# One weight grain of a decoder block loaded as 120 rows and 8 rows

## The chip, the cores and the metric

The kernel runs on the eight cores of one Trainium2 chip. Each core works out 64 of the 512 tokens and brings all the weights into its own on-chip memory; the cores don't talk to each other. The metric is the device time in microseconds of the slowest core.

## The reference, cut to what matters

One layer with model width 1024, 512 tokens, everything in float32:

```python
x = x + 0.5 * swiglu(rmsnorm(x, ffn1_norm), w_gate1, w_up1, w_down1)     # width 2816
p = rmsnorm(x, mix_norm) @ w_in                                          # 1024 x 1536 -> u | v | z
y_a = gelu(u) * (causal W_s, chunks of 128, applied to rmsnorm(gelu(v)) + b_s)
y_b = (mean of the last 2/4/8/16 tokens of z, minus z) @ w_pool * scale
x = x + concat(y_a, y_b) @ w_out                                         # 1024 x 1024
x = x + 0.5 * swiglu(rmsnorm(x, ffn2_norm), w_gate2, w_up2, w_down2)     # width 2816
return rmsnorm(x, final_norm)
```

The weights are six matrices of 1024 x 2816, one of 1024 x 1536 and one of 1024 x 1024, some 80 MB that each core reads once.

## The kernel before, in words

**The stream.** The host cuts the weights into 76 grains of 1 MB, each 128 rows (one for each partition) of 2048 float32, that is 8 KB a row. `plan_stream` gives their order: 22 grains of gate and up columns and 11 of the down projection for the first feed-forward part (grains 0 to 32), 2 each for v, z and u, 4 for the output projection (33 to 42), and again 22 and 11 for the second feed-forward part (43 to 64 and 65 to 75). The last grain, 75, is in `PIECED`: it comes as four pieces of 256 KB with a semaphore each.

**The ring.** `w_raw` has 19 slots (`RING`), and grain n goes to slot n % 19. SyncE issues the loads in stream order (`load`, line 219): from grain 19 on it waits until TensorE has counted `w_used` up to n - 18, which says that the slot's former grain is used up, and then issues one DMA for the grain (line 223), or four for the last one (line 226). Each adds 16 to its semaphore when it has landed: grains that share a slot share the semaphore `w_loaded[n % RING]`. After the first 20 grains SyncE also issues the small loads of the mixer and the final gain. At the very end it waits for the two halves of the result and stores them (line 243).

**TensorE** takes the grains in the same order. `arrived` (line 250) is called ahead of every matmul that reads a grain and waits, at the grain's first block, until the slot's semaphore shows that this grain and all before it in the slot have landed. In the first feed-forward part and the z projection the weights are the stationary operand (lines 284, 297, 383); in the others the activations are, and the weights stream through (lines 307, 340, 366). The second down projection (`down_own`, line 340) takes its grains 65 to 75 at the end of the kernel, eight matmuls for each grain; ahead of its last three grains stand the two transposes of the last hidden blocks (line 329).

**The end.** After the last matmul VectorE adds the result to x (line 519), ScalarE squares it (line 461), TensorE sums the squares (line 448), GpSimd takes the root (line 687), and VectorE and ScalarE scale the two halves of the output.

**Grain 50** is the eighth of the gate and up grains of the second feed-forward part. It goes to slot 12, which grains 12, 31, 50 and 69 use in turn, so its load waits for `w_used` to reach 32.

Of the kernel before, what the change touches and what calls it, by code (L numbers as in the profile page):

```python
# [11 lines left out]
P = 128  # L12
# [17 lines left out]
RING = 19  # L30
# [30 lines left out]
LAST = N_GRAINS - 1  # L61
AT = {what: n for n, what in enumerate(STREAM)}
PIECED = {LAST}


def build_block(nc: bass.Bass, x_t, stream, columns, pool_count, pool_w, spatial_w, spatial_bias, final_gain, out):
    with ExitStack() as ctx:  # L67
        def sb(name, shape, dt=F32):
            return ctx.enter_context(nc.sbuf_tensor(name, shape, dt))

        def sem(name):
            return ctx.enter_context(nc.semaphore(name))

        w_raw = sb("w_raw", [P, RING, GRAIN])
# [68 lines left out]
        w_loaded = [sem(f"w_loaded{s}") for s in range(RING)]  # L143
        piece_loaded = {(n, i): sem(f"piece_loaded{n}_{i}") for n in PIECED for i in range(PIECES)}
        half_set = sem("half_set")
# [65 lines left out]
        def piece(i):  # L211
            return slice(i * BANK, (i + 1) * BANK)
# [4 lines left out]
        @block.sync  # L217
        def _(sp):
            def load(n, pieces=range(PIECES)):
                if n >= RING:  # L220
                    sp.wait_ge(w_used, n - RING + 1)
                if n not in PIECED:
                    sp.dma_start(w_raw[:, n % RING, :], stream[n]).then_inc(w_loaded[n % RING], 16)
                    return
                for i in pieces:
                    sp.dma_start(w_raw[:, n % RING, piece(i)], stream[n, :, piece(i)]).then_inc(piece_loaded[n, i], 16)

            for n in range(MIXER_LOADS):
                load(n)
            sp.dma_start(counts[:, :, :], pool_count).then_inc(counts_loaded, 16)  # L230
            sp.dma_start(w_pool[:, :], pool_w).then_inc(pool_loaded, 16)
            sp.dma_start(w_spatial[:, :], spatial_w).then_inc(spatial_loaded, 16)
            for e in range(2):
                sp.dma_start(bias_bc[e * HEAD_DIM:(e + 1) * HEAD_DIM, :, :],
                             spatial_bias[e:e + 1, :, :].to_broadcast([HEAD_DIM, PAIRS, OWN])).then_inc(
                    bias_loaded[e], 16)
            sp.dma_start(gain_row[:, :], final_gain).then_inc(gain_loaded, 16)
            for n in range(MIXER_LOADS, N_GRAINS):
                load(n)
            for h in range(2):  # L240
                sp.wait_ge(out_ready[h], 1)
                cut = slice(h * 2 * P, (h + 1) * 2 * P)
                sp.dma_start(out[:, cut], x_gained[:, cut]).then_inc(out_stored[h], 16)
            for h in range(2):
                sp.wait_ge(out_stored[h], 16)

        @block.tensor
        def _(pe):
            HALVES = (slice(0, OWN), slice(OWN, P))

            def arrived(n, i):

                if n in PIECED:
                    if i % 4 == 0:
                        pe.wait_ge(piece_loaded[n, i // 4], 16)
                elif i == 0:
                    pe.wait_ge(w_loaded[n % RING],
                               16 * sum(m % RING == n % RING and m not in PIECED for m in range(n + 1)))

            def norm_sum(norm, k):  # L260
                pe.wait_ge(squared, KD * norm + k + 1)
# [11 lines left out]
            def gate_up(b):  # L273
                g = b // 2
                if b % 2 == 0 and g >= 2:
                    pe.wait_ge(hidden_ready, g - 1)
                n = AT["gate_up", 0, b]
                for side in range(2):
                    cut = slice((2 * side + b % 2) * P, (2 * side + b % 2 + 1) * P)
                    for k in range(KD):  # L280
                        arrived(n, KD * side + k)
                        if b == 0 and side == 0:
                            pe.wait_ge(xm_ready, k + 1)
                        last = nc.tensor.matmul(ps[:, GU_BANK[g % 2], cut], block_of(n, KD * side + k),  # L284
                                                xm[:, k, :], start=k == 0, stop=k == KD - 1)
                last.then_inc(w_used, 1)

            def down(j):
                if j >= 2:
                    pe.wait_ge(down_read, j - 1)  # L290
                for b in range(FB):
                    i = j * FB + b
                    n = AT["down", 0, i // BLOCKS]
                    arrived(n, i % BLOCKS)
                    if j == 0 and b % 2 == 0:
                        pe.wait_ge(hidden_ready, b // 2 + 1)
                    last = nc.tensor.matmul(ps[:, DOWN_BANK[j % 2], 0:P], block_of(n, i % BLOCKS),  # L297
                                            hidden[:, b, :], start=b == 0, stop=b == FB - 1)
                    if i % BLOCKS == BLOCKS - 1:
                        last.then_inc(w_used, 1)  # L300
                    elif b == FB - 1:
                        last.then_inc(down_done, 1)
# [8 lines left out]
            def gate_up_own(c):  # L311

                if c >= 2:
                    pe.wait_ge(hown_ready, c - 1)
                width, per = WIDE[c][1], BANK // WIDE[c][1] * 2
                for k in range(KD):
                    n = AT["gate_up", 1, 4 * c + k // per]
                    arrived(n, k % per * 2 * width // P)
                    last = pair(GU_BANK[c % 2], xm[:, k, 0:OWN], n, k % per * 2 * width, width, width,
                                k == 0, k == KD - 1)  # L320
                    if k % per == per - 1:
                        last.then_inc(w_used, 1)
# [39 lines left out]
            for k in range(KD):  # L362
                n, i = AT["v", k // 4], k % 4
# [14 lines left out]
            for c in range(PAIRS):  # L378
                for k in range(KD):
                    i = KD * c + k  # L380
                    n = AT["z", i // BLOCKS]
# [5 lines left out]
            for k in range(KD):  # L387
                n, i = AT["u", k // 4], k % 4
# [26 lines left out]
            for at_g, g in enumerate((2, 3, 0, 1)):  # L415
                pe.wait_ge(*((yb_ready, 1) if g >= 2 else (ya_ready, 1)))
                n = AT["out", g]
# [371 lines left out]
```

## Time and profile before

| | us |
|---|---|
| Median of 3 runs | 258.1 |
| Fastest and slowest of them | 256.62, 284.12 |
| The profiled execution | 258.13 |
| Its span on the slowest core (core 2) | 256.4 |
| TensorE busy with matmuls | 229.4 |
| Share of the 16 DMA engines taken by the queue of SyncE | 93.0% |

The span runs from the first to the last instruction of a core; the execution's own time has 1.7 us around it. The profile's slices are fortieths of the span, 6.4 us each, and the DMA row in them is the mean busy share of the core's 16 DMA engines in tenths. Asked for a shorter stretch, the same view gives slices of a fortieth of that stretch.

### The profile page before, as it was taken

What the parts mean: (1) busy time and instruction counts of PE and PEld (TensorE: products, weight loads), DVE (VectorE), ACT (ScalarE), POOL (GpSimd) and SP (SyncE); (2) the same over time, 40 slices, a digit from 0 to 9 for tenths busy, and PEclk for the clock granted to TensorE, in tenths of its full rate; (3) what the DMA queues carried; (4) which work ended last, traced back from release to release, by engine and by line L of the source; (5) the groups of instructions that cost most, each with busy time, mean ns of one, the idle gap of its engine ahead of it and who ended that gap; (6) DMA issues with size and microseconds to landing.
All of it is one profiled execution on the core that took longest, in us unless ns stands there. A gap on an engine that the chain in (4) does not pass through costs nothing.

```text
span 256.4 us, 3539 instructions; the slowest of 8 cores (253.9 to 256.4 us)
## 1 busy us (share of the span) xinstructions
PE 229.4 (89%) x1592; PEld 168.0 (66%) x1592; DVE 36.1 (14%) x97; ACT 20.4 (8%) x41; POOL 5.8 (2%) x15
## 2 busy tenths in 40 slices
PE   0059999999999999999999999979999999987791
PEld 0059999999999999899999497523333333422220
DVE  0020111110011111212111224220110111100002
ACT  2000000000000000000000220210111011000001
POOL 1001000000010000000000020000000000000000
PEclk9999999999999999999999999999888888888886
DMA  6999999999999999999999999999999999999921
GB/s 139 276 368 340 320 354 339 343 351 343 298 332 335 330 334 344 343 340 345 345 335 348 345 341 355 325 313 335 340 349 337 360 330 349 344 341 349 284 79 41
DMA packets 12707, 81.51 MB, mean 318 GB/s; under 512 B 1554, under 2 KB 2066, under 8 KB 3092
## 3 DMA queue, kind: packets, MB, share of 16 engines
q1 hardware_dynamic: 12260, 80.75, 93.0%
q10 hardware_dynamic: 432, 0.54, 0.9%
q8 instruction: 12, 0.20, 0.3%
q14 instruction: 3, 0.02, 0.1%
HBM read 81.02 MB, written 0.26 MB: 317 GB/s over the span
## 4 chain that ended last, share of the span: by engine, by line
PE 63%; issue 28%; DMA 6%; DVE 1%; ACTq 0%; POOLq 0%; POOL 0%; ACT 0%
PE ps L284 31%; PE ps L297 16%; PE ps L307 7%; DMA x_win<-in_x 6%; PE ps L383 3%; PE ps L366 3%; PE ps L262 1%; PE ps L427 0%; PE ps L357 0%; PE ps L396 0%; DVE xm L513 0%; DVE x_own L656 0%; PE ps L431 0%; PE ps L404 0%; POOLq L67 0%
## 5 line engine op out<-in xcount | busy, mean ns | idle before, releaser
L284 PE MATMUL ps<-xm,w_raw 128*128 128x128 f32 x704 | 82.0, 280 | 15.5 <-DVE xm L522 15.5
L284 PEld LDWEIGHTS ps<-xm,w_raw 128*128 128x128 f32 x704 | 81.3, 197 | 15.8 <-issue 13.9
L307 PE MATMUL ps<-w_raw,xm 128*64 128x512 f32 (+1 forms) x224 | 50.4, 610 | 0.8 <-DVE xm L513 0.8
L297 PE MATMUL ps<-hidden,w_raw 128*128 128x128 f32 x352 | 41.1, 277 | 0.0
L297 PEld LDWEIGHTS ps<-hidden,w_raw 128*128 128x128 f32 x352 | 39.9, 192 | 0.8 <-issue 0.8
L307 PEld LDWEIGHTS ps<-w_raw,xm 128*64 128x64 f32 x224 | 17.0, 151 | 28.5 <-issue 24.6
L340 PE MATMUL ps<-w_raw,hidden 128*64 128x512 f32 x88 | 24.7, 705 | 4.2 <-DMA w_raw<-in_stream 4.0
L340 PEld LDWEIGHTS ps<-w_raw,hidden 128*64 128x64 f32 x88 | 7.1, 154 | 19.9 <-issue 18.6
L513 DVE TENSOR_TENSOR gated<-ps,r_wide 128x256 f32<-128x256 f32 x11 | 4.7, 425 | 57.8 <-PE ps L284 57.7
L478 ACT ACTIVATE gated<-gated 128x256 f32<-128x256 f32 x11 | 4.6, 417 | 77.5 <-DVE gated L513 77.5
L513 DVE TENSOR_TENSOR h_own<-ps,gated 64x512 f32<-64x512 f32 (+1 forms) x6 | 3.9, 648 | 34.5 <-ACT gated L501 34.5
L458 ACT ACTIVATE square<-x_win 128x128 f32<-128x128 f32 (+1 forms) x10 | 3.7, 374 | 52.4 <-DVE x_win L516 39.5
L307 PE MATMUL ps<-w_raw,y_t 128*64 128x512 f32 x32 | 7.7, 597 | 0.0
L501 ACT ACTIVATE gated<-ps,r 64x512 f32<-64x512 f32 (+1 forms) x6 | 3.9, 646 | 45.8 <-PE ps L307 36.1
L383 PE MATMUL ps<-xm,w_raw 128*128 128x80 f32 x64 | 7.4, 276 | 0.0
L366 PE MATMUL ps<-w_raw,xm 128*128 128x512 f32 x16 | 7.3, 602 | 0.0
L383 PEld LDWEIGHTS ps<-xm,w_raw 128*128 128x128 f32 x64 | 7.2, 192 | 0.0
L564 DVE SCALAR_TENSOR_TENSOR scratch<-ps,r_wide 128x128 f32<-128x128 f32 x8 | 2.3, 292 | 33.2 <-PE ps L297 33.2
L687 POOL TENSOR_TENSOR r<-means,minus_half 128x1 f32<-128x1 f32 x4 | 2.2, 550 | 194.4 <-DVE means L534 194.4
L522 DVE TENSOR_SCALAR xm<-x_win,cols 128x128 f32<-128x128 f32 x16 | 4.0, 284 | 16.6 <-DMA cols<-in_columns 13.5
L329 PEld LDWEIGHTS ps<-ident,h_own 64*128 64x128 f32 x22 | 1.9, 147 | 5.4 <-issue 5.4
L513 DVE TENSOR_TENSOR hidden<-ps,gated 128x256 f32<-128x256 f32 x11 | 4.7, 425 | 5.3 <-ACT gated L478 5.3
(67 smaller groups left out, 58.8 us busy)
## 6 DMA issues: line engine op xcount, KB each, us to landing
w_raw<-in_stream SPq DMA_DIRECT2D x75, 1024.0 KB, 33.1
w_raw<-in_stream SPq DMA_DIRECT2D x4, 256.0 KB, 27.0
x_win<-in_x ACTq DMA_DIRECT2D x2, 256.0 KB, 12.2
w_pool<-in_pool SPq DMA_DIRECT2D x1, 256.0 KB, 28.6
w_spatial<-in_spatial SPq DMA_DIRECT2D x1, 256.0 KB, 26.1
out_own<-x_gained SPq DMA_DIRECT2D x2, 128.0 KB, 1.8
counts<-in_count SPq DMA_DIRECT2D x1, 128.0 KB, 31.0
bias_bc<-in_bias SPq DMA_DIRECT2D x2, 64.0 KB, 23.8
```

Source lines behind the costliest of these rows:

```text
L262: last = nc.tensor.matmul(ps[:, SUM_BANK, 0:1], square[:, k, :], ones[:, 0:1], start=k == 0, stop=k == KD - 1)
L284: last = nc.tensor.matmul(ps[:, GU_BANK[g % 2], cut], block_of(n, KD * side + k), xm[:, k, :], start=k == 0, stop=k == KD - 1)
L297: last = nc.tensor.matmul(ps[:, DOWN_BANK[j % 2], 0:P], block_of(n, i % BLOCKS), hidden[:, b, :], start=b == 0, stop=b == FB - 1)
L307: made = nc.tensor.matmul(ps[rows, bank, 0:width], stat, span(n, lo + e * apart, width), start=first, stop=last)
L340: last = nc.tensor.matmul(ps[rows, OUT_BANK, :], hidden[:, b, 0:OWN], span(n, i * BANK, BANK), start=b == 0, stop=b == FB - 1)
L366: last = nc.tensor.matmul(ps[:, V_BANK, :], xm[:, k, :], span(n, i * BANK, BANK), start=k == 0, stop=k == KD - 1)
L383: last = nc.tensor.matmul(ps[:, Z_BANK, c * ZT:(c + 1) * ZT], block_of(n, i % BLOCKS), xm[:, k, P - ZT:], start=k == 0, stop=k == KD - 1)
L458: nc.scalar.activation(square[:, cut, :], x_win[:, cut, :], ACT.Square).then_inc(squared, n)
L478: nc.scalar.activation(silu[:, g % 2, :], gate[:, g % 2, :], ACT.Silu).then_inc(silu_ready, 1)
L501: nc.scalar.activation(gated[OWN:, c % 2, 0:width], ps[0:OWN, GU_BANK[c % 2], 0:width], ACT.Silu, scale=r[0:OWN, 2:3]).then_inc(silu_ready, 1)
L513: return nc.vector.tensor_tensor(dst, a, b, ALU.mult)
L522: return nc.vector.tensor_scalar(dst, a, column, None, ALU.mult)
```

## The change

Grain 50 is named in a new set, `UNEVEN`. Its load is issued as two DMAs, the first of 120 rows and the second of the last 8 rows, into the same slot and on the same semaphore, each adding 16. TensorE's wait in `arrived` counts 32 for that grain, so the wait for grain 50 stands at 16 x (1 + 1 + 2) = 64 where it was 48, and the one for grain 69, the next in the slot, at 80 where it was 64. All other grains are issued and waited for as before. By the words that describe the change, the 120 rows go over 15 DMA engines (8 rows, 64 KB each) and the 8 rows over 8 of them (one row, 8 KB each).

```diff
 PIECED = {LAST}
+
+UNEVEN = {50}
...
             def load(n, pieces=range(PIECES)):
                 if n >= RING:
                     sp.wait_ge(w_used, n - RING + 1)
+                if n in UNEVEN:
+                    for rows in (slice(0, 120), slice(120, P)):
+                        sp.dma_start(w_raw[rows, n % RING, :], stream[n, rows, :]).then_inc(w_loaded[n % RING], 16)
+                    return
                 if n not in PIECED:
                     sp.dma_start(w_raw[:, n % RING, :], stream[n]).then_inc(w_loaded[n % RING], 16)
                     return
...
                 elif i == 0:
                     pe.wait_ge(w_loaded[n % RING],
-                               16 * sum(m % RING == n % RING and m not in PIECED for m in range(n + 1)))
+                               16 * sum(1 + (m in UNEVEN) for m in range(n % RING, n + 1, RING)))
```

## Rows read from the trace of the kernel before

**Rows 1.** Spans of the cores, with the mean granted clock of TensorE.

```profile
core 1: 255.4 us, clock 0.999
core 2: 256.4 us, clock 0.937
core 5: 254.8 us, clock 0.995
core 6: 255.5 us, clock 0.990
```

**Rows 2.** Page, fortieths of the span of core 2, and its main DMA queue.

```profile
DMA  6999999999999999999999999999999999999921
GB/s 139 276 368 340 320 354 339 343 351 343 298 332 335 330 334 344 343 340 345 345 335 348 345 341 355 325 313 335 340 349 337 360 330 349 344 341 349 284 79 41
q1 hardware_dynamic: 12260, 80.75, 93.0%
```

**Rows 3.** Waits of matmuls, core 2, from 200 us: total us, times, longest us.

```profile
PE ps L340 <- DMA w_raw<-in_stream: 4.0, 5, 1.1
```

**Rows 4.** Timeline of TensorE's matmuls, core 2, 229 to 251 us.

```profile
230.52 2.33 PE L340 MATMUL ps<-w_raw,hidden 128*64 128x512 f32 x8 [0.82 <-DMA w_raw<-in_stream]
233.53 2.33 PE L340 MATMUL ps<-w_raw,hidden 128*64 128x512 f32 x8 [0.68 <-DMA w_raw<-in_stream]
236.54 2.33 PE L340 MATMUL ps<-w_raw,hidden 128*64 128x512 f32 x8 [0.67 <-DMA w_raw<-in_stream]
239.59 2.33 PE L340 MATMUL ps<-w_raw,hidden 128*64 128x512 f32 x8 [0.72 <-DMA w_raw<-in_stream]
241.85 0.35 PE L329 MATMUL ps<-ident,h_own 64*128 64x64 f32 x2
243.34 6.90 PE L340 MATMUL ps<-w_raw,hidden 128*64 128x512 f32 x24 [1.14 <-DMA w_raw<-in_stream]
```

**Rows 5.** Timeline of core 2's end: weight load behind a pause, and the first step after.

```profile
245.78 0.25 PEld L340 LDWEIGHTS ps<-w_raw,hidden 128*64 128x64 f32 x4 [1.17 <-issue]
...
250.37 0.75 DVE L519 SCALAR_TENSOR_TENSOR x_own<-ps,half_r,x_own 128x512 f32<-128x512 f32 x1 [7.84 <-PE ps L340]
```

**Rows 6.** Microseconds of core 2; last two columns DMA share of 16 engines, GB/s.

```profile
244.00:245.00 1.00, 1.00 (x8) 0.28 (x4) 0.00 (x0) 0.00 (x0) 0.00 (x0) 0.81 0.54 209
245.00:246.00 1.00, 0.87 (x6) 0.22 (x4) 0.00 (x0) 0.00 (x0) 0.00 (x0) 0.81 0.18 68
246.00:247.00 1.00, 1.00 (x6) 0.33 (x5) 0.00 (x0) 0.00 (x0) 0.00 (x0) 0.81 0.13 49
247.00:248.00 1.00, 1.00 (x8) 0.34 (x6) 0.00 (x0) 0.00 (x0) 0.00 (x0) 0.81 0.06 23
248.00:249.00 1.00, 1.00 (x7) 0.34 (x5) 0.00 (x0) 0.00 (x0) 0.00 (x0) 0.81 0.00 0
```

**Rows 7.** DMA of 240 to 250 us in quarters of a microsecond, cores 2, 5, 6.

```profile
core 2 of [0, 1, 2, 3, 4, 5, 6, 7], span 256.4 us
...
GB/s 254 164 213 229 205 246 188 164 131 262 311 361 410 434 336 377 311 189 188 147 98 74 49 49 49 49 49 49 25 25 33 8 0 0 0 0 0 0 0 0
...
core 5 of [0, 1, 2, 3, 4, 5, 6, 7], span 254.8 us
...
GB/s 238 270 295 229 180 344 360 311 229 205 221 311 262 197 238 139 156 131 107 98 74 74 74 82 74 74 74 25 0 0 0 0 0 0 0 0 0 0 0 0
...
core 6 of [0, 1, 2, 3, 4, 5, 6, 7], span 255.5 us
...
GB/s 279 246 188 213 221 238 131 213 246 344 410 352 361 336 344 295 320 197 164 164 90 98 74 49 33 25 25 25 25 25 25 8 0 0 0 0 0 0 0 0
```

**Rows 8.** The grains' DMAs, core 2: issue times (ns) and time to landing (us).

```profile
L223 SPq DMA_DIRECT2D w_raw<-in_stream x75: 327/2497/8190, 0.8 to 210.5; - x75
...
DMA to landing us min/median/max: 8.7/33.1/37.9
```

## The prediction

> **What bounds the kernel now.** I read the cores first. Core 2 is the slowest with 256.4 us, core 6 stands 0.9 us below it [rows 1]. The page's slices come next: the DMA engines are nine tenths busy or more from the second slice to the thirty-seventh, at 330 to 350 GB/s nearly throughout, and the queue of SyncE alone takes 93.0% of the sixteen engines' span [rows 2]. So the kernel is a stream of weights, and the rest has to fit round it. The waits say where the stream is felt: in core 2, TensorE waits for a grain only five times, all in the second down projection, 4.0 us together [rows 3]. The timeline shows them. The groups of eight matmuls, one grain each, start at 230.52, 233.53, 236.54 and 239.59 us, about 3.02 us apart, while a group takes 2.33 us [rows 4]. There the pace is the grains' pace.
>
> Two of those steps give my unit price. A grain in 3.02 us over sixteen engines means that each engine brings its 64 KB in 3.02 us and one 8 KB row in 0.38 us.
>
> **How the stream ends.** A grain counts as landed when its slowest engine has brought its share. The engines don't end together: in core 2 the busy share is 0.54 in the microsecond from 244, then 0.18, 0.13, 0.06 and 0 [rows 6]. One engine of sixteen is 0.06. The quarters show it more sharply: 49 GB/s is two engines, 25 GB/s one. Core 2 has two alone from 245.5 to 247.0 us and one alone from 247.0 to 247.75 or a little more, 0.75 to 1.0 us [rows 7]. In core 6 one is alone for six quarters with a remnant at either side, about 1.8 us; in core 5 three end almost together [rows 7]. So in the slowest core one engine is last by about 0.9 us, and whatever takes work from exactly this engine brings the last grains forward by as much, until the next one is last.
>
> **The change, part by part.**
>
> - *Removed:* 64 KB from the sixteenth engine, 3.02 us of its time, near two thirds of the stream. Its queue is never empty from there on, by the steady busy share [rows 2], so it would be 3.02 us earlier with every later grain. Of this only the distance to the second last engine is a gain: 0.9 us in core 2, if the sixteenth is the last one. From below it is 0, if another engine is last; from above 1.8 us, core 6's figure [rows 7], since no core that I read has more.
> - *Does the gain reach the end in core 2?* The last 24 matmuls start at 243.34 after a wait for a grain, and there is one more pause of 1.17 us ahead of the weight load at 245.78 [rows 4, 5], which is the grain before the last. From there TensorE has two grains of work, 16 matmuls, until VectorE's addition at 250.37 [rows 5]: 4.6 us without a wait, as long as the four pieces come in behind it. The pieces end their transfer by 248 us [rows 6, 7]. So it is the landing of grain 74 that sets the end, and that too is by the last engine. Move it by 0.9 us and the end moves by 0.9 us: the starts of grain 73, at 243.34, and of the four grains ahead of it wait for landings as well [rows 4] and move with them, the transposes at 241.85 among them, so nothing else comes to be late in their place.
> - *Added:* one row, 8 KB, on each of eight engines, 0.38 us of each. If the second last is one of them, the gain is 0.5 us and not 0.9. I take no deduction, since eight of sixteen is an even chance and the figure is small, and keep 0.4 us for the range.
> - *Added:* one more issue on SyncE. The issues of a whole grain took 0.33 us at least, 2.50 in the median and 8.19 at most [rows 8]. Behind it in SyncE's queue stands the load of grain 51, with all later ones. A grain lands 33.1 us after its issue in the median [rows 8], eleven grains' time at 3.02 us, so even 8.19 us comes out of a store four times as large: 0 on the path. Without that cover it would cost its full length.
> - *The wait:* TensorE now asks for 64 on grain 50 and needs both parts. Queued behind it is everything of TensorE, but in core 2 no matmul waits for a grain between 200 and 230 us, and grain 50's use is earlier still [rows 3, 4]. The second part follows the first within one row's time, 0.38 us, so 0 again.
>
> The sum for core 2 is -0.9 us. The profiled execution took 258.13 us with a span of 256.4; the median of the runs is 258.1, so both give **257.2 us**. Core 6, the next, has 1.8 us to gain itself, core 5 none but stands at 254.8 [rows 1]; none overtakes core 2 at 255.5.
>
> **A rule against it.** The rows show which time an engine ends, and never which engine it is. The Trainium skill, "DMA: Bandwidth & Descriptors", Latency and other measured facts, says that engines 7 and 15 are usually slower than the rest, but puts it (as a guess) to the descriptor rings of the GpSimd path. This kernel issues its loads from SyncE and ScalarE, so by that reason the sixteenth has no lag here, and the time stays 258.1; by the bare observation it is one of the last two, and 257.2 stands. The same page, Rules for kernel authors, advises against splitting a transfer by partitions, as both parts run on the same engines.
>
> **The rivals.**
>
> 1. *Another engine is last.* Then the 64 KB are taken where nobody waits: 258.1 us. For it: the one, two and three engines left at the end differ from core to core [rows 7], which looks more like chance than like one slow engine; against it: core 2 and core 6 both have a single straggler.
> 2. *The last engine is one of the eight that get a row more.* Every grain after 50 then lands 0.38 us later, and the end goes with it: 258.5 us, slower than before. Its place is the landing of grain 74 in core 2, and it decides where the last engine is among those eight; there it can't be outweighed, as relief of the sixteenth does nothing for it.
> 3. *The change doesn't do what it says:* the 120 rows go over fewer engines. Over eight, each brings 15 rows, 5.7 us in place of 3.02, and the eight are 2.7 us behind: 260.8 us at worst. Over five, 24 rows are 9.1 us, 6.1 more, and that alone passes 2%. Nothing in the rows speaks for it, as no load of 120 rows is in them.
>
> **How the numbers follow.** 2% is 5.2 us, about what a measurement of this kernel can tell from no change. One engine's whole share of a grain is 3.02 us, so no case of mine is faster by that much. Chances: forecast 0.45, rival 1 0.32, rival 2 0.16, rival 3 0.04 (0.02 of it beyond 2%), and 0.03 for something else. Faster by over 2% gets 0.02, slower 0.03, within 0.95. For the range: the forecast counted from the fastest run, 256.62 - 0.9 = 255.7, with 0.1 given up, is 255.8 at the low end; rival 2 at 258.5 with 0.3% from run to run, 0.8 us, is 259.3, and I stop at 259.2. Rival 3 is left out. The likeliest case's own range is 256.3 (the 1.8 us of the upper bound) to 258.1.
>
> **What would show it.** Right: in the changed profile the run of 25 GB/s at the end of core 2 is shorter or gone and that of several engines ends together; the starts at 230.52 and after, and the addition at 250.37, all stand 0.5 to 0.9 us earlier; the waits for grains are as many. Rival 1: one engine alone for the same 0.75 to 1.0 us and the same end. Rival 2: alone for 0.4 us longer, and all starts as much later. Rival 3: several engines left behind together at the end, and TensorE waiting for grains well before 230 us. The forecast is wrong if the straggler of core 2 keeps its distance, or if it closes up and the end doesn't move.

## The result, and the profile after

The changed kernel takes 260.3 us (median of 6 runs, 259.12 to 261.2) against 257.21 us for the kernel before: a ratio of 1.0121, with a 95% interval of 1.0095 to 1.0148. It is 3 us slower, where 0.9 us of gain was forecast. The profiled execution took 261.2 us, the slowest of the six. Executions in which a die was disturbed, such as the 284.12 us among the times of the kernel before, count in the medians given here and below, but in no ratio and no mean of spans.

The cores first, in the same view as [rows 1]:

```profile
core 0: 259.5 us, clock 0.996
core 1: 252.9 us, clock 0.993
core 2: 252.7 us, clock 0.997
core 3: 257.6 us, clock 0.998
```

They differ far more than before: two of them are faster than any core of the execution profiled before (the lowest there was 253.9), and core 0 is 3.1 us above the old slowest [rows 1]. Over the six runs the mean of the eight spans is 256.5 us and the slowest 258.5 on average; in 24 runs of the kernel before, taken beside the first experiments below, they were 254.7 and 256.1. So the average core lost 1.8 us, and the slowest 0.6 us more, by a wider spread. That makes 2.4 of the 3.1 us between the two times; the rest is within what the runs of one kernel scatter.

The page's slices of core 0 (6.5 us each) show where, beside [rows 2]:

```profile
DMA  6999999999999999999999999999999999999911
GB/s 130 297 358 330 325 352 336 349 335 346 307 313 346 341 342 338 345 342 336 342 346 328 345 349 346 215 253 391 318 332 349 349 340 350 342 346 342 328 45 40
```

Up to the 25th slice nothing has changed. Then come 215 and 253 GB/s, where there were 325 and 313, and 391 after them, two slices of 318 and 332, and from there the old 340 to 350. The engines are busy all the while. In stretches of 5 us (last two columns: DMA share, GB/s), core 0:

```profile
160.00:165.00 5.00, 5.00 (x42) 2.78 (x42) 1.69 (x4) 1.96 (x3) 0.00 (x0) 1.00 0.97 287
165.00:170.00 5.00, 5.00 (x35) 2.76 (x32) 0.00 (x0) 0.00 (x0) 0.00 (x0) 1.00 1.03 175
170.00:175.00 5.00, 3.43 (x17) 1.19 (x16) 1.38 (x2) 0.72 (x2) 0.00 (x0) 1.00 0.98 269
175.00:180.00 5.00, 5.00 (x26) 1.60 (x22) 0.00 (x0) 0.00 (x0) 0.00 (x0) 1.00 1.03 400
...
185.00:240.00 55.00, 40.73 (x204) 13.95 (x202) 5.33 (x10) 3.19 (x5) 0.00 (x0) 1.00 1.00 342
```

and core 1, its neighbour:

```profile
165.00:170.00 5.00, 4.28 (x28) 1.94 (x24) 0.68 (x1) 0.00 (x0) 0.00 (x0) 1.00 0.98 203
170.00:175.00 5.00, 4.15 (x22) 1.63 (x24) 0.70 (x2) 0.72 (x2) 0.00 (x0) 1.00 1.00 405
175.00:180.00 5.00, 5.00 (x26) 1.78 (x24) 0.31 (x2) 0.24 (x1) 0.55 (x1) 1.00 1.03 408
```

Core 0 of the kernel before, from 165 to 175 us:

```profile
165.00:170.00 5.00, 5.00 (x37) 2.86 (x35) 0.00 (x0) 0.00 (x0) 0.00 (x0) 1.00 0.98 306
170.00:175.00 5.00, 3.43 (x17) 1.18 (x15) 1.38 (x2) 0.72 (x2) 0.00 (x0) 1.00 0.98 320
```

All eight cores have the dip at once: between 165 and 170 us they move 170 to 241 GB/s, where before they moved 306 to 344.

A busy share of 1.03 at 175 GB/s, where 342 is usual, says that each packet takes about twice its usual time: the engines don't lack work, they are held up in it. Core 0 moved 5 x (287 + 175 + 269 + 400) = 5.66 MB in these 20 us. At the 324 GB/s that the slices 26 to 28 of the kernel before average [rows 2] it would be 6.48 MB; the difference is worth 2.4 us of the stream at 342 GB/s. Core 1 is through the slow stretch some 3 us earlier than core 0, and ends 6.6 us earlier.

TensorE feels nothing of it at once. Its waits (total us, times, longest) and timeline in core 0:

```profile
PE ps L346 <- DMA w_raw<-in_stream: 8.5, 10, 1.5
PE ps L313 <- DMA w_raw<-in_stream: 8.2, 8, 1.5
```

```profile
172.82 7.09 PE L313 MATMUL ps<-w_raw,xm 128*64 128x512 f32 x32 [0.78 <-DVE xm L519]
...
199.27 1.94 PE L313 MATMUL ps<-w_raw,xm 128*64 128x512 f32 x8 [0.65 <-DMA w_raw<-in_stream]
202.45 1.94 PE L313 MATMUL ps<-w_raw,xm 128*64 128x512 f32 x8 [1.24 <-DMA w_raw<-in_stream]
...
249.73 3.65 PE L346 MATMUL ps<-w_raw,hidden 128*64 128x512 f32 x16 [0.53 <-DMA w_raw<-in_stream]
```

The first wait for a grain stands at 199.27 us, some 27 us behind the slow stretch: until then the grains that lay ready in the ring were used up. In [rows 4] the waits begin at 230.52, but that is no fair comparison: core 2 ran with a granted clock of 0.81 there [rows 6] and took 2.33 us for eight matmuls, and so fell behind the stream late. In the six cores of the kernel before that kept the full clock the first wait stands between 205.64 and 211.34 us. The earliest, core 5:

```profile
205.64 1.94 PE L307 MATMUL ps<-w_raw,xm 128*64 128x512 f32 x8 [1.15 <-DMA w_raw<-in_stream]
```

In the changed kernel it stands between 199.27 and 213.04. So in core 0 the waits begin some 6 us sooner than in any core before, and not 31. From the first wait on the kernel goes at the stream's pace, and whatever the stream has lost stands in the end. Also the last start, 249.73, still waits for a grain, so the tail hangs on the landing of grain 74 as before. The DMA of 240 to 255 us in core 0 (slices of 0.375 us):

```profile
GB/s 328 459 328 339 306 366 268 251 300 350 371 361 421 432 322 235 175 153 126 104 93 82 60 66 11 27 22 27 27 22 27 11 0 0 0 0 0 0 0 0
```

One engine is alone at the end for at least six slices, 2.25 us, where it was 0.75 to 1.0 us in the slowest core before [rows 7]. In this core the straggler has not been helped; in core 2 of the same execution no engine is left alone for more than a slice.

### The profile page after: what moved, and what is told of

Same layout as the page of the kernel before. It is cut to its first block, busy times and chain, and to the rows that moved or that the text cites. A ratio compares the mean times of both kernels' runs of the same rounds, so it can differ in the third digit from the quotient of the medians.

```text
span 259.5 us, 3540 instructions; the slowest of 8 cores (252.7 to 259.5 us)
## 1 busy us (share of the span) xinstructions
PE 220.1 (85%) x1592; PEld 166.0 (64%) x1592; DVE 36.1 (14%) x97; ACT 20.4 (8%) x41; POOL 5.8 (2%) x15
## 4 chain that ended last, share of the span: by engine, by line
PE 62%; issue 29%; DMA 6%; DVE 1%; ACTq 0%; POOLq 0%; POOL 0%; ACT 0%
PE ps L290 31%; PE ps L303 15%; PE ps L313 7%; DMA x_win<-in_x 6%; PE ps L389 3%; PE ps L372 3%; PE ps L268 1%; PE ps L433 0%; PE ps L363 0%; PE ps L402 0%; DVE x_own L662 0%; DVE xm L519 0%; PE ps L437 0%; PE ps L410 0%; POOLq L69 0%
## 5 line engine op out<-in xcount | busy, mean ns | idle before, releaser
L313 PE MATMUL ps<-w_raw,xm 128*64 128x512 f32 (+1 forms) x224 | 44.1, 537 | 9.0 <-DMA w_raw<-in_stream 8.2
L313 PEld LDWEIGHTS ps<-w_raw,xm 128*64 128x64 f32 x224 | 15.2, 136 | 33.3 <-issue 18.5
L346 PE MATMUL ps<-w_raw,hidden 128*64 128x512 f32 x88 | 21.1, 600 | 8.5 <-DMA w_raw<-in_stream 8.5
L346 PEld LDWEIGHTS ps<-w_raw,hidden 128*64 128x64 f32 x88 | 6.5, 136 | 21.6 <-issue 21.2
L588 DVE COPY hidden<-ps 128x256 f32<-128x256 f32 (+1 forms) x6 | 2.4, 403 | 22.7 <-PE ps L335 22.5
## 6 DMA issues: line engine op xcount, KB each, us to landing
x_win<-in_x ACTq DMA_DIRECT2D x2, 256.0 KB, 12.2
```

Source lines behind the costliest of these rows:

```text
L313: made = nc.tensor.matmul(ps[rows, bank, 0:width], stat, span(n, lo + e * apart, width), start=first, stop=last)
L346: last = nc.tensor.matmul(ps[rows, OUT_BANK, :], hidden[:, b, 0:OWN], span(n, i * BANK, BANK), start=b == 0, stop=b == FB - 1)
```

## The experiments

All but the probes change only how grain 50 (or the grains named) is brought; the sum of `then_inc` and the wait in `arrived` follow the number of DMAs. The excerpts are shortened, and those on the rows are set against the changed kernel. The times are compared with those of the kernel before on the same chip.

**Is it the second DMA?** Cut by columns, all 128 rows in both:

```diff
-                    for rows in (slice(0, 120), slice(120, P)):
-                        sp.dma_start(w_raw[rows, n % RING, :], stream[n, rows, :])...
+                    for cut in (slice(0, 1920), slice(1920, GRAIN)):
+                        sp.dma_start(w_raw[:, n % RING, cut], stream[n, :, cut])...
```

> Grain 50 still goes out as two DMAs, but cut by columns: 128 rows of 1920 columns and 128 rows of 128 columns, 15 to 1 in bytes as in the change. Theory A (the slow thing is that a transfer of 120 rows hands its rows to the engines in another pattern): no slow stretch, DMA rate near 340 GB/s between 165 and 175 us where the change had 170 to 270, and a time within 0.5 us of before, 257.2. Theory B (any second DMA on one grain, with its issue and second semaphore, costs): the same 3 us as the change, about 260.

258.4 us, ratio 1.0015 (0.9981 to 1.0049). The page's GB/s slices, to be read at the 26th and 27th number in this and the following lines:

```profile
GB/s 198 302 338 347 325 331 340 358 337 337 307 367 303 311 340 342 348 338 342 347 347 343 342 343 344 342 298 329 344 351 331 351 346 351 335 346 343 272 125 41
```

342 and 298: no slow stretch, and the mean of the eight spans over the runs is 254.8 us against 254.7 before. Theory B falls; another issue and another semaphore cost nothing that shows.

**Is it the 8 rows?** The second DMA is left out, so the last 8 rows keep what the slot held before and the kernel's result is not the right one:

```diff
-                    for rows in (slice(0, 120), slice(120, P)):
+                    for rows in (slice(0, 120),):
```

> Only the DMA of 120 rows is issued for grain 50; the last 8 rows keep what the slot held before (left out: 8 rows of one grain). Theory A (the 120 rows are slow): the slow stretch of 170 to 270 GB/s between 165 and 175 us stays and the time is 259 to 260. Theory C (the 8 rows on 8 engines are the slow part, as they put a row on engines that are late or all go to few partitions): no slow stretch, and with 64 KB taken from one engine and nothing added the time is 256.3 to 257.2.

260.28 us, ratio 1.011 (1.0036 to 1.0185):

```profile
GB/s 137 299 343 340 340 345 337 345 342 345 301 370 303 334 334 342 337 341 340 359 339 327 342 334 344 252 249 377 315 344 342 350 327 355 336 349 348 282 124 41
```

The slow stretch is there without the 8 rows, and the mean span is 256.7 us. Theory C falls. Whatever the relief alone gives, 64 KB off the sixteenth engine with nothing added elsewhere, it doesn't show beside this loss.

**Is it the unequal load?** 112 and 16 rows, both multiples of 16, so every engine gets as much as before:

```diff
+                    for rows in (slice(0, 112), slice(112, P)):
```

> Grain 50 as 112 rows and 16 rows. Both numbers divide by 16, so all sixteen engines get 7 rows and 1 row and no engine is relieved. Theory A in the form 'anything but 128 rows loses the good pattern': a slow stretch as in the change, time 258.5 to 260.5. Theory A in the narrow form 'blocks of eight consecutive rows put all engines on half of the places': with blocks of seven the stretch is shorter, time 257.5 to 259. Theory D (it is the unequal load of the sixteen engines that costs): no slow stretch, 257.2.

259.4 us, ratio 1.0078 (1.0045 to 1.011):

```profile
GB/s 189 300 350 343 324 357 326 350 348 338 296 322 340 331 331 327 357 343 336 339 350 336 340 338 343 255 234 384 315 352 340 343 339 352 341 333 348 303 144 41
```

Theory D falls: equal load, same dip. The time lies in the range of theory A's wide form (258.5 to 260.5) and 0.4 us above that of the narrow one, too little to part the two.

Three more ways to deal the same 128 rows to sixteen engines with equal load, sent together: eight DMAs of 16 rows with a step of 8, eight DMAs of 16 neighbouring rows, and two halves.

```diff
+                    for rows in [slice(r, P, 8) for r in range(8)]:          # step of 8
+                    for rows in [slice(16 * r, 16 * r + 16) for r in range(8)]:  # neighbours
+                    for rows in (slice(0, 64), slice(64, P)):                # halves
```

> Grain 50 goes out as eight DMAs of 16 rows with a step of 8 (rows 0, 8, ... 120, then 1, 9, ... and so on). All sixteen engines bring 64 KB of it, none is relieved, and if the rows are dealt out in order the engine number e gets rows 8e to 8e+7, as in the transfer of 120 rows. Theory P (where the engines write in the on-chip memory counts: they get in each other's way when several write to the same group of rows): the slow stretch of 190 to 270 GB/s between 165 and 175 us is there as in the change, and the time is 259 to 261. Theory D (unequal load of the engines): no slow stretch, 257.2 to 258. The Trainium skill, SBUF - State Buffer, Door 1: The DMA port swizzle, says that a partition's bits decide which of 16 ports it is written through; partitions 8e at the same step reach half of them.

261.18 us, ratio 1.0096 (1.0045 to 1.0146):

```profile
GB/s 142 272 363 346 327 349 334 349 347 337 298 323 330 337 335 332 344 339 347 341 354 343 339 344 344 243 263 382 316 339 348 351 339 352 341 344 348 324 46 41
```

> Grain 50 as eight DMAs of 16 neighbouring rows each, so that engine e gets rows e, 16+e, 32+e and so on. Equal load again, and as many DMAs as the kernel with a step of 8. Theory P: at any one DMA the sixteen engines write to 16 neighbouring rows, closer together than with the step of 8, so the slow stretch is longer, 100 to 200 GB/s, and the time above that kernel's, 261 to 265. Theory N (the number of DMAs or short DMAs as such): the same time as with the step of 8. Theory D: no slow stretch. By the port table of the Trainium skill, SBUF - State Buffer, Door 1, sixteen neighbouring partitions share four ports.

260.76 us, ratio 1.0061 (1.0007 to 1.0116):

```profile
GB/s 184 298 350 343 326 343 333 348 338 339 303 327 340 334 333 342 337 348 344 349 328 333 344 340 348 199 258 407 304 345 342 357 331 357 332 345 344 303 74 41
```

> Grain 50 as rows 0 to 63 and rows 64 to 127, two DMAs of 16 engines with 4 rows each. Theory P: each half of the rows is reached by fewer ways than all 128, so a slow stretch, about half the rate for a grain's length, +1 to +2.5 us, 258 to 260. Theory D or B: none, within 0.5 us of before.

260.52 us, ratio 1.0071 (1.0023 to 1.012):

```profile
GB/s 138 278 367 341 322 351 332 351 345 339 297 324 340 330 335 351 339 353 338 320 335 343 348 345 349 256 249 397 313 340 343 355 336 354 336 355 348 321 69 41
```

All three dip alike and are followed by 382 to 407 GB/s; their mean spans, 256.1 to 256.7 us over three or four runs each, don't rank them. Theory P has the dip right and its degree wrong: 16 neighbouring rows should have been clearly the worst, with a time of 261 to 265, and its dip (199, 258) costs no more than the others. What the six splits by rows share is that each of their DMAs has fewer than 128 rows. That an engine then gets other rows than those it gets from a DMA of all 128 is the likely reason, but no view shows which engine brings which row.

**Or is it the reading side?** Grains 50 and 51 lie woven in HBM, and each is read with every second row by one DMA of 128 rows:

```diff
+                    both = stream[50:52].rearrange("n p f -> (n p) f")
+                    sp.dma_start(w_raw[:, n % RING, :], both[n - 50:2 * P - 51 + n:2, :])...
```

> Grains 50 and 51 lie woven in HBM, row by row, and each is loaded by one DMA of 128 rows that reads every second row of the 2 MB; the on-chip side is that of the kernel before. Theory S (it is the dealing of on-chip rows to engines that makes the other splits slow): no slow stretch, 320 GB/s or more between 165 and 170 us, time within 0.6 us of before. Theory H (it is the order in which the engines read HBM): a slow stretch of some 200 GB/s as in the change, for two grains, time 2 us or more above before.

258.12 us, ratio 1.0014 (0.9984 to 1.0045):

```profile
GB/s 138 296 350 343 339 340 335 336 341 346 305 331 348 332 335 341 323 354 334 331 332 341 343 341 354 318 322 353 346 343 345 351 323 316 349 341 339 289 82 41
```

318 and 322: no dip, though every row is read from another place and at twice the distance. Theory H falls, for this one other order of reading. Theory S is what is left of the two; whether it is the dealing of the on-chip rows or the mere count of rows in a DMA isn't parted by any run here. In the trace of each of the six splits by rows all eight cores move 170 to 265 GB/s between 165 and 170 us, in the traces of this kernel and of the cut by columns 298 to 339.

**Does the loss add up?** Four grains in the way of the change:

```diff
-UNEVEN = {50}
+UNEVEN = {47, 50, 53, 56}
```

> Four grains in place of one (47, 50, 53 and 56) go out as 120 and 8 rows. Theory P: each brings a slow stretch, and the loss of the stream adds up, four times the 1 to 2 us by which the cores' mean grew in the change, so 262 to 268. Theory R (the change's loss is a relative shift between the cores that one disturbance brings and more do not add to): 260 to 261.

275.73 us, ratio 1.0631 (1.0568 to 1.0694), still more than theory P gave. The GB/s slices of its page (6.8 us each):

```profile
GB/s 138 298 340 354 328 357 329 348 340 332 335 324 322 351 339 345 343 337 343 347 341 346 294 247 269 281 210 271 186 279 393 331 333 346 348 345 329 187 23 38
```

From the 23rd to the 30th slice the stream runs at 186 to 294 GB/s, and only behind the last split comes the one slice of 393. Seen by the microsecond, this core does start to catch up in between: it moves 369 and 377 GB/s from 163 to 165 us, and 369 and 377 again from 175 to 177, until the rate falls again. The mean span is 268.8 us, 14 above the kernel before, so a split costs 3.5 us here where one alone cost 1.8. Theory R falls.

**Does the place matter?** The split on grain 72:

```diff
-UNEVEN = {50}
+UNEVEN = {72}
```

> The change's split on grain 72, three grains from the end, in place of grain 50. After the slow stretch of grain 50 the stream ran at some 400 GB/s for 5 to 8 us and so won back about half of what it had lost. Theory K (that catching up is real): near the end there is less room for it, so the cores' mean grows by more than the 1.8 us of the change, to +2.5 to +3.5 us, time 260.5 to 262. Theory L (the loss is the same wherever the split stands, 1.8 us on the mean, +3 in time): 260. Theory M (at the end the last engines are behind the slow stretch anyway, the early ones have slack): less than the change, 258.5 to 259.5.

262.62 us, ratio 1.0183 (1.0108 to 1.0258), dearer than at grain 50, as theory K said, and a little above its range (the mean span is 3.9 us above before). The timeline of TensorE and two stretches of core 3 (third column from the end: granted clock) show a second part of the price:

```profile
233.89 1.94 PE L346 MATMUL ps<-w_raw,hidden 128*64 128x512 f32 x8 [2.38 <-DMA w_raw<-in_stream]
238.79 2.53 PE L346 MATMUL ps<-w_raw,hidden 128*64 128x512 f32 x8 [2.97 <-DMA w_raw<-in_stream]
246.10 3.68 PE L346 MATMUL ps<-w_raw,hidden 128*64 128x512 f32 x8 [4.78 <-DMA w_raw<-in_stream]
```

```profile
240.00:245.00 5.00, 1.32 (x4) 0.00 (x0) 0.00 (x0) 0.00 (x0) 0.00 (x0) 0.50 0.97 243
245.00:250.00 5.00, 3.90 (x10) 1.15 (x10) 0.00 (x0) 0.00 (x0) 0.00 (x0) 0.50 0.53 204
```

After pauses of 2.38 and 2.97 us the granted clock stood at 0.50, that is 1.2 GHz, from 240 us on, through a third pause of 4.78 us; the eight matmuls behind it took 3.68 us where they take 1.94 at the full clock. So the extra over grain 50 may not all be missing room to catch up; the share of each was not measured apart.

**Which engine is last?** Sixteen tiny DMAs behind the last weight piece, of 1 to 16 rows:

```diff
+            for k in range(1, 17):
+                sp.dma_start(probes[k - 1][0:k, :], stream[0, 0:k, 0:16]).then_inc(probed[k - 1], 16)
```

> The kernel before with sixteen tiny DMAs behind the last weight piece, of 1, 2, ... 16 rows of 64 bytes, each to a tile of its own. A DMA of k rows lands when the last of its first k engines has got there, so the landing time as a function of k rises wherever a later engine than all before it joins. If the sixteenth engine is the last, as the change supposes, the landing jumps by about 1 us between 15 and 16 rows on most cores. If the last engine is another one, by chance, the jump stands at another k and differs from core to core, and 15 and 16 rows land together. Time within 0.5 us of before, 257.2.

257.79 us, ratio 1.0 (0.9962 to 1.0038). Issue (start in us) and time to landing of the two last probes, core 0:

```profile
L243 SPq DMA_DIRECT2D probe15x<-in_stream x1: 532/532/532, 237.4 to 237.4; - x1
...
L243 SPq DMA_DIRECT2D probe16x<-in_stream x1: 554/554/554, 237.9 to 237.9; - x1
```

```profile
probe15x<-in_stream SPq DMA_DIRECT2D x1, 0.9 KB, 12.2
probe16x<-in_stream SPq DMA_DIRECT2D x1, 1.0 KB, 11.8
```

237.4 + 12.2 = 249.6 and 237.9 + 11.8 = 249.7: no step. The view has no landing for a DMA of fewer rows, so the next kernel lets GpSimd wait for each probe in turn and write a small tile behind it:

```diff
+            for k in range(1, 17):
+                pool.wait_ge(probed[k - 1], 16)
+                nc.gpsimd.memset(marks[k - 1][:, :], 0.0)
             root(3)
```

> The kernel before with sixteen tiny DMAs of 1 to 16 rows behind the last weights, as in the first probe, and GpSimd now waits for each in turn and writes a mark behind it, so that the timeline of GpSimd shows when each landed. If the first probe is right, on no core do the marks of 16 and of 15 rows stand further apart than their neighbours, about 0.2 us; the largest step stands at 1 to 11 rows and differs from one pair of cores to the next. If the sixteenth engine is last, the step of about 1 us stands at 16.

257.56 us, in one execution. The marks in GpSimd's timeline, core 2:

```profile
246.93 0.09 POOL L715 MEMSET mark09x<- 16x1 f32 x1
248.00 0.09 POOL L715 MEMSET mark10x<- 16x1 f32 x1 [0.98 <-DMA probe_to<-in_stream]
248.17 0.09 POOL L715 MEMSET mark11x<- 16x1 f32 x1
...
248.84 0.09 POOL L715 MEMSET mark15x<- 16x1 f32 x1
249.02 0.09 POOL L715 MEMSET mark16x<- 16x1 f32 x1
```

Two neighbours stand 0.15 to 0.21 us apart, but the tenth is 1.07 us behind the ninth: with its tenth row a probe reaches an engine that is late. This takes k rows to go over the first k engines, as the description of the change does; the steps fit that, and nothing else here shows it. The last such step stands at the 10th row in cores 2, 3 and 7, the 2nd in cores 1 and 5, the 7th in core 4; cores 0 and 6 have none. It never stands at the 16th.

> The same probes and marks in the changed kernel. The sixteenth engine has brought 64 KB less, so it can't be last: no step at 16. If the last engine is again one of the first eleven, as in the first probe, nothing was to be won by relieving the sixteenth on any core, and the eight row parts of 8 KB may fall on the last one. The time is that of the change, 259 to 261.

260.53 us, in one execution. The last step is at the 11th row in core 0 (1.94 us), the 10th in cores 2 and 6 (3.62 and 1.88 us), the 6th in cores 4 and 5, the 7th in core 7, the 2nd in core 1 (3.29 us); core 3 has none. It is never at the 16th.

The sixteen probes have a fault that I saw only afterwards: the first engine answers all of them, and that fills 2.7 us in which a late engine of a high number can hide. Hence four probes, in both kernels:

```diff
-            for k in range(1, 17):
+            for k in (9, 10, 15, 16):
```

> The kernel before with four probes only, of 9, 10, 15 and 16 rows, and a mark of GpSimd behind each. With sixteen probes the first engine answers all of them, some 0.18 us each, and a sixteenth engine that is last by less than 2.7 us could hide behind that; with four it can hide behind 0.6 us at most, and behind the step of 0.2 us from the probe ahead. If the sixteenth engine is last on any core, its mark stands more than 0.2 us behind that of 15 rows there. If not, marks 15 and 16 stand 0.15 to 0.2 us apart on all eight cores, and where the tenth engine is last, as the sixteen probes showed on some, the large step is that between 9 and 10 rows.

259.45 us, beside 259.14 of the kernel before. Core 7, the slowest:

```profile
250.77 0.09 POOL L715 MEMSET mark10x<- 16x1 f32 x1
250.95 0.09 POOL L715 MEMSET mark15x<- 16x1 f32 x1
251.12 0.09 POOL L715 MEMSET mark16x<- 16x1 f32 x1
```

Marks 15 and 16 stand 0.17 to 0.20 us apart on all eight cores. On core 2 mark 10 is 2.45 us behind mark 9; on the other seven the last engine is among the first nine, or hides within the 0.2 to 0.6 us that four probes leave.

> The same four probes in the changed kernel. The sixteenth engine, with 64 KB less, is never last: marks 15 and 16 stand 0.15 to 0.2 us apart on all cores. The step of the tenth engine, or of one before it, is as large as in the kernel before or larger, up to 3.6 us as in the sixteen probes, since those engines were not relieved and the slow transfer set them apart further.

260.33 us. Core 6, the slowest:

```profile
248.36 0.09 POOL L721 MEMSET mark10x<- 16x1 f32 x1
251.47 0.09 POOL L721 MEMSET mark15x<- 16x1 f32 x1 [3.02 <-DMA probe_to<-in_stream]
251.65 0.09 POOL L721 MEMSET mark16x<- 16x1 f32 x1
```

Here one of the eleventh to fifteenth engines is last, by 3.1 us, and in core 0 one of them by 0.85 us, which my expectation (the tenth or one before it) had not. Marks 15 and 16 are 0.17 to 0.20 us apart on all cores, so again the sixteenth is on none of them last by more than the 0.6 us that could hide.

## Why the prediction was wrong, point by point

- *What bounds the kernel* held: the stream of grains does, and the landing of the late grains sets the end. (The busy row of [rows 2] stays at nine tenths to the 38th slice and not the 37th, which changes nothing.)
- *Core 2 as the measure:* it was the slowest by its clock and not by its straggler, which I overlooked. In core 6, whose last engine was alone for twice as long, the last 16 matmuls start at the same moment as the weight load for them in core 2, 245.78 [rows 5], and the addition comes 0.83 us earlier than core 2's, at 250.37 [rows 5]:

```profile
245.77 3.65 PE L340 MATMUL ps<-w_raw,hidden 128*64 128x512 f32 x16 [0.52 <-DMA w_raw<-in_stream]
...
249.54 0.75 DVE L519 SCALAR_TENSOR_TENSOR x_own<-ps,half_r,x_own 128x512 f32<-128x512 f32 x1 [6.76 <-PE ps L340]
```


Core 2 needed 4.6 us for the same work at the clock of 0.81 [rows 6]. The 1.17 us that I read as its last pause is one of the weight load; the matmuls stood idle for 0.13 us of that microsecond [rows 6].

- *Removed, -0.9 us.* The size of the straggler's lead was read rightly, its identity was not known, and I gave the sixteenth engine 0.45. The four probes show it on no core, before or after, last by more than the 0.2 to 0.6 us that could hide behind them, so no run shows anything of the 0.9: the premise of rival 1, though not its time. The sign that I named for being right, one engine's run at the end of core 2 gone, did appear, and core 2 ended 3.7 us earlier. That was luck of the one execution: in another of the changed kernel, the one with sixteen probes, the tenth engine of core 2 came 3.62 us late. The sentence that weighed the Trainium skill's remark on engines 7 and 15 ("DMA: Bandwidth & Descriptors", Latency and other measured facts) asked the right question; the probes do not agree with the bare remark for the sixteenth.
- *Added, 0.38 us for a row: the failing step.* I priced all rows of the new transfers at the pace of the old ones, 3.02 us for eight rows. No row of the trace showed a transfer of other than 128 rows of 8 KB, so this price wanted bounds, and it got none. In its place the runs showed that from grain 50 on the whole stream of every core, all engines together, runs at half to three quarters of its rate for 6 to 12 us (170 to 241 GB/s where it was 306 to 344), and that is +1.8 us on the mean span after the catching up. The kernel with the 120 rows alone has it all; the one cut by columns has none of it.
- *The issue and the wait, 0:* right, by the kernel cut by columns. The wait for grain 50 doesn't appear; the late waits from 199.27 us on are those of the stream.
- *"None overtakes core 2":* wrong by the spread. Core 0 became the slowest, its neighbour the second fastest.
- *Rival 2* named a place that can be real, as on five of eight cores in either kernel no step of the sixteen probes stands behind the eighth row, but 0.38 us is far less than what happened. *Rival 3* came nearest in time, 260.8, by luck: splits with equal load on all sixteen engines dip as well, and a busy share of 1.03 leaves no room for idle engines. The sign that it named, waits well before 230 us, was no sign at all: six cores of the kernel before have them.
- *The range* ended at 259.2, built from rival 2. The bound for an unseen form of transfer would have carried it past 260.

One place that I had not weighed: the Trainium skill, "SBUF - State Buffer", Door 1: The DMA port swizzle, with "DMA: Bandwidth & Descriptors", The descriptor swizzle, says that in a transfer of 128 partitions each engine writes through one port of its own. The runs agree that this transfer is a special case. They do not show ports, and by the table 16 neighbouring rows, on four ports, should be slower than the rest; the times don't bear that out for eight such DMAs in flight together (ratios 1.0061, 1.0096 and 1.0071).

Open are the mechanism inside the chip by which DMAs of fewer rows slow the stream, why the slow stretch outlasts the one grain, and why some cores leave it so much sooner than others.

## What to carry to other kernels

Don't relieve a DMA engine by cutting a partition-wide transfer into rows: every such cut tried here made the stream run at 200 to 260 GB/s in place of 320 to 340 for some ten microseconds, whereas a cut by columns cost nothing that shows (1.0015, 0.9981 to 1.0049). Before balancing engines find out which one is last, with a few tiny DMAs of k rows at the end of the stream; here it differed from core to core and run to run, so no fixed choice would have served. And a disturbance of a saturated stream shows up as waits only when the buffers are used up, so look for the cause in the GB/s row and not where the waits begin. Compare waits only between cores with the same granted clock: at 0.81 a core's first wait came 25 us later than at the full clock.

## What the runs showed of the hardware that I had not expected

- *A saturated stream can run faster for a while.* After the slow stretch core 0 moved 400 GB/s for 5 us and core 1 405, at the same 1.00 to 1.03 busy share that gives 342 at other times. The Trainium skill, "DMA: Bandwidth & Descriptors", Specifications, gives about 358 GB/s for a core when both of a pair read; here all eight cores were above it at once, at 400 to 421 GB/s from 175 to 180 us. What pays for it isn't settled.
- *Cores part.* Core 1 left the slow stretch before core 0, with 405 GB/s while core 0 had 269, and ended 6.6 us ahead, in the one execution that was profiled.
- *The clock follows the stream.* With the split at grain 72 the granted clock of core 3 was 0.50 from 240 to 250 us, after pauses of 2.38 and 2.97 us in TensorE's work, and eight matmuls took 3.68 us in place of 1.94.
